# Output matrices of the experts issued by ScalarE, input matrices by the sync engine

**Profiler page.** How to read it: one execution, slowest core, us unless ns; L and a number is a source line. 1 busy time by engine, 2 the same in 40 slices (tenths; PEclk the granted TensorE clock), 3 DMA queues, 4 the chain that set the end, 5 groups by cost and what they waited for, 6 DMA issues and landing times.

```text
span 1212.4 us, 15083 instructions
## 1 busy us (share of the span) xinstructions
PE 1001.7 (83%) x5700; PEld 673.6 (56%) x5700; DVE 457.9 (38%) x835; ACT 318.5 (26%) x569; POOL 245.0 (20%) x356
## 2 busy tenths in 40 slices
PE   5999988888787886597999868798798878789288
PEld 4886874544443443476867455686454444345176
DVE  3348645120101011864399645445321111101484
ACT  3432213222112122323351433412221212112221
POOL 0002112232222211162100000012132222221135
PEclk9999997899989898698999979897899999999789
DMA  9524127999999996336212200006699999999601
GB/s 337 172 78 165 53 114 286 334 387 383 401 389 402 402 396 231 137 123 218 71 69 72 102 1 1 35 35 248 224 389 382 395 404 391 398 388 380 245 3 67
DMA packets 63743, 282.18 MB, mean 233 GB/s; under 512 B 17105, under 2 KB 20305, under 8 KB 47313
## 3 DMA queue, kind: packets, MB, share of 16 engines
q1 hardware_dynamic: 42752, 245.41, 52.5%
q0 software_dynamic: 11392, 21.00, 5.3%
q10 hardware_dynamic: 9552, 15.14, 3.4%
HBM read 275.23 MB, written 23.07 MB: 246 GB/s over the span
## 4 chain that ended last, share of the span: by engine, by line
PE 54%; DMA 28%; DVE 7%; issue 5%; ACT 4%; POOL 1%; SPq 1%; POOLq 0%; DVEq 0%
DMA wa<-in_e_w_in 26%; PE ps L1174 9%; PE ps L1063 9%; PE ps L1065 9%; PE ps L1064 9%; PE ps L1188 4%; PE ps L1038 2%; PE ps L1012 2%; PE ps L1166 2%; ACT C L805 1%; PE ps L1049 1%; PE ps L955 1%; PE ps L980 1%; PE ps L972 1%; PE ps L1158 1%
## 5 line engine op out<-in xcount | busy, mean ns | idle before, releaser
L1174 PE MATMUL ps<-wa,XT 128*64 128x256 f32 x1984 | 253.0, 413 | 78.9 <-DMA wa<-in_e_w_in 76.6
L1174 PEld LDWEIGHTS ps<-wa,XT 128*64 128x64 f32 x1984 | 155.6, 149 | 197.4 <-issue 145.9
L1548 DVE TENSOR_TENSOR XT<-XT,ps 128x128 f32<-128x128 f32 x64 | 18.4, 288 | 394.0 <-ACT XT L850 394.0
L1188 PE MATMUL ps<-wb,XT 128*64 128x512 f32 x496 | 119.7, 605 | 0.0
L565 POOL TENSOR_SCALAR rstd<-mv 128x1 f32<-128x1 f32 x20 | 26.3, 1313 | 396.8 <-DVE mv L1482 396.8
L846 ACT ACTIVATE XT<-ps 128x256 f32<-128x256 f32 x64 | 24.5, 383 | 294.5 <-PE ps L1174 294.5
L1038 PE MATMUL ps<-ident,X 128*128 128x128 f32 x192 | 32.6, 329 | 68.4 <-issue 42.3
L1065 PE MATMUL ps<-wb_r,XT_r 128*128 128x512 f32 x192 | 75.7, 394 | 0.0
L1551 DVE COPY B<-ps 64x512 f32<-64x512 f32 x64 | 44.4, 694 | 76.7 <-PE ps L1188 76.7
L1038 PEld LDWEIGHTS ps<-ident,X 128*128 128x128 f32 x192 | 27.6, 170 | 74.5 <-issue 54.3
L1063 PE MATMUL ps<-wb_r,C_r 128*128 128x512 f32 x152 | 60.7, 399 | 7.4 <-DVE XT_r L1469 3.8
(11 more groups left out here) (233 smaller groups left out, 1706.4 us busy)
## 6 DMA issues: line engine op xcount, KB each, us to landing
wa<-in_e_w_in SPq DMA_DIRECT2D x62, 2048.0 KB, 27.0
wb<-in_e_w_out SPq DMA_DIRECT2D x62, 1024.0 KB, 21.8
wa<-y_rows ACTq DMA_DIRECT2D x8, 1024.0 KB, 8.2
wa<-in_a_w_in SPq DMA_DIRECT2D x3, 2048.0 KB, 13.7
wa<-in_b_w_in SPq DMA_DIRECT2D x3, 2048.0 KB, 8.5
wa<-in_a_w_out SPq DMA_DIRECT2D x2, 2048.0 KB, 7.7
x_rows<-C ACTq DMA_DIRECT2D x8, 512.0 KB, 2.7
A<-in_e_w_in SPq DMA_DIRECT2D x2, 2048.0 KB, 9.2
```

The source lines that it names most:

```text
L1174: last = mm(ps[n * BLK:(n + 1) * BLK, 2 + k, 0:FF], XGT[k][:, c, :], tile[:, c, n * FF:(n + 1) * FF], start=(c == 0), stop=(c == KD - 1))
L1188: last = mm(ps[n * BLK:(n + 1) * BLK, 4 + 2 * k + n, :], HT[k][:, c, :], tile[:, c, n * BANK:(n + 1) * BANK], start=(c == 0), stop=(c == 1))
```

**Old kernel.**

- time, median of 3 runs: 1213.71 us (1210.83 to 1216.49)
- the profiled execution's own time: 1214.21 us
- span of its profile: 1212.4 us
- TensorE (PE) busy: 1001.7 us, 83%
- VectorE (DVE), ScalarE (ACT), GpSimd (POOL) busy: 457.9, 318.5, 245.0 us
- chain that ended last: PE, DMA: 54%, 28% of the span
- of it, waits for `wa<-in_e_w_in`: 26%
- idle time of TensorE ended by `wa<-in_e_w_in`: 76.6 us
- queue q1, of the sync engine: 245.41 MB
- mean rate of all DMA: 233 GB/s

**Reference program.**

```python
# top 1 of 4 groups, then top 2 of its 8 experts; gate is 0 for experts not chosen
for g in range(N_EGROUPS):
    h = jnp.einsum('td,edf->tef', xt, w_in_g[g])     # w_in: 1024 x 512 per expert, 2 MB
    a, b = jnp.split(h, 2, axis=-1)
    h = jax.nn.silu(a) * b * gate[:, g, :, None]
    out = out + jnp.einsum('tef,efd->td', h, w_out_g[g])   # w_out: 256 x 1024, 1 MB
```

**Modification.** The sync engine issues only input matrices from the fifth expert on. The output matrix of the expert that takes a ring slot next is issued by ScalarE, right behind its copy out of PSUM of the output product that used the slot last; ScalarE has waited for that product already. The loop of ScalarE ends one pass earlier, and that pass is written out, since the matrices of the last experts stand one tile further on. The first four output matrices and that of expert 28 are still the sync engine's.

```diff
@@ load_experts, sync engine
                 for j in range(RING):
                     e = sp.snap(it * RING + j)
                     before = sp.snap(it * RING + (l * NE + j + 1 - RING))
-                    sa, sb_ = (WA_E[l] + j) % RING, (WB_E[l] + j) % RING
+                    sa = (WA_E[l] + j) % RING
                     sp.wait_ge(wa_used, before)
                     sp.dma_start(wa[sa][:], e_w_in[l, bass.ds(e, 1)].rearrange(ROWS_OF_ONE, p=P)).then_inc(wa_full[sa], 16)
-                    sp.wait_ge(wb_used, before)
-                    sp.dma_start(wb[sb_], e_w_out[l, bass.ds(e, 1)].rearrange(ROWS_OF_ONE, p=P)).then_inc(wb_full[sb_], 16)
...
                 for e in range(ASIDE + 1, NE):
-                    nb = WB_E[l] + tile_of(e)
                     load_expert(l, e)
-                    load_wb(nb, wb[nb % RING], e_w_out[l, e].rearrange(ROWS_IN, p=P))
@@ blocks, ScalarE
                         if not (first and j == 0):
                             halves(wb_turn, 1 - k, (j - 1) % RING, scattered)
 
+                            slot = (WB_E[l] + j - 1) % RING
+                            if not static:
+                                e = act.snap(it * RING + (j + RING - 1))
+                                src = e_w_out[l, bass.ds(e, 1)].rearrange(ROWS_OF_ONE, p=P)
+                                act.dma_start(wb[slot], src).then_inc(wb_full[slot], 16)
+                            elif it * RING + j + RING - 1 < STREAMED:
+                                n = it * RING + j + RING - 1
+                                src = e_w_out[l, n + (n >= ASIDE)].rearrange(ROWS_IN, p=P)
+                                act.dma_start(wb[slot], src).then_inc(wb_full[slot], 16)
+
                 transposed(1, 0)
                 blocks(0)
                 blocks(1)
-                with act.Fori(2, NE // RING - 1) as it:
+                with act.Fori(2, NE // RING - 2) as it:
                     blocks(it)
+                blocks(NE // RING - 2)
                 blocks(NE // RING - 1)
```

**Estimate beforehand.** The prediction took weight transfers to bound both expert streams. Per layer, 5.3 us lost to delivery order less about 1 us regained at the stream's start made twice 4 us, so 1221 us, between 1209 and 1229.

**After the run.** The kernel now needs 2.8% more time.

The changed kernel takes 1246.57 us (median of 4 runs, 1242.55 to 1249.12) against 1212.62 us before (median of 4 runs): 1.0283 times as long, with a 95% interval of 1.0256 to 1.031. It is 34 us slower.

A forecast was written before the change was run, and what follows sets the result against it.

The forecast's parts named there:

- output matrices would be delivered ahead of input matrices: Experts' stream: some two output matrices (2.1 MB) more delivered whenever an input matrix lands, 5.3 us once per layer.
- weight transfers bind the experts' stretch before the change: Both expert streams: DMA engines busy throughout at 395 GB/s, about 8.9 us an expert; the last experts bound by TensorE.
- issuing an input matrix 3.5 us earlier buys nothing but backlog: Sync engine in the stream: input matrices issued about 3.5 us earlier, no gain with the DMA engines never idle.
- ScalarE has time for the issues: ScalarE in the stream: time to spare, so the 0.33 us of an issue costs nothing.
- an output matrix on a queue of its own lands after about 9 us: Output matrices in the stream: landing after 9 us where one queue took 21.7 us, roughly 12 us sooner.
- the input matrices so fall 5.3 us behind per layer: Stream of each layer: 2.1 MB at 395 GB/s makes TensorE fall 5.3 us behind, not won back in the last experts.
- it shares the engines at once, as the gathered rows already do: Output matrix on its own queue: served at once beside the backlog, like gathered rows that land in 8.6 us.
- the rows' 8.6 us: Gathered rows before the change: landing in 8.6 us beside the weights' backlog, the basis for estimating 9 us.
- two queues might bring 2 to 3% more bandwidth, the way to the other side: Some 200 us of each stream: 2% gives 8 us, 3% with half the shift 1206 us; chance of over 0.5% faster 0.15.

**Why the prediction was wrong.**

The prediction was 1221 us (1209 to 1229), slower by a little, because output matrices would be delivered ahead of input matrices. Measured were 1246.57 us. The direction was right, but by luck: another mechanism, which the prediction had counted at nothing, made most of the loss.

The main cause: the change gives the DMA engines a third busy queue, and busy queues are served the same number of packets, one each in turn. In the changed kernel the queues of SyncE, ScalarE and GpSimd were served 654, 652 and 652 packets between 280 and 320 us, so a turn, with one packet of 16 KB, one of 8 KB and one of the rows, takes 0.98 us. Each expert's gathered and scattered rows want 10 turns per engine, 9.8 us. That is more than the 8.96 us that an expert took before, and the kernel now goes at 9.99 us an expert. Gathers land after 36.9 us and not 8.6, and waits for them are 24% of the chain that ended last. In the first layer four trips round the ring of gathered rows, 16 experts, took 157.7 us (299.20 to 456.94). At 8.96 us each they would have taken 143.4, so this is 14.4 of the 15.9 us that the layer lost; the second lost 19.6. The second queue alone, with input matrices issued as late as before, took 1245.13 us, 2.5% more than before.

Point by point:

- That weight transfers bind the experts' stretch before the change: right. An input matrix was waited for 28 us at a time, with the DMA engines never idle.
- That issuing an input matrix 3.5 us earlier buys nothing but backlog: nearly right. With the earlier issue alone, all on one queue, the kernel took 1211.07 us, 0.9977 of before (0.996 to 0.9994), and matrices stood 30.2 us in the queue for 27.0.
- That ScalarE has time for the issues: right. It now waits 84.9 us for scatters, which it didn't before, but its issues don't stand on the chain.
- That an output matrix on a queue of its own lands after about 9 us, and the input matrices so fall 5.3 us behind per layer: missed. It landed after 22.6 us. It has 144 packets, 9 per engine (8 of data and a tiny one), and 9 turns are 8.8 us. But in the first experts of a layer, where TensorE is the limit, one is issued every 6.3 us. So a line forms, and it drains slowly: 29.6 us to landing for those issued between 280 and 320 us, 16.9 us between 420 and 440. The 5.3 us was large even by its own terms: landing 12 us sooner at one output matrix per 8.9 us puts 1.4 of them ahead, not two. Whether such an effect exists where output matrices do overtake is open. With input matrices in halves they landed after 10.5 us, and two queues were 10 us above one (1220.33 against 1209.99), but TensorE's idle time for input matrices was only 5 us longer.
- The step that failed is "it shares the engines at once, as the gathered rows already do". The prediction took the rows' 8.6 us as proof that a short transfer on its own queue is safe beside a backlog, and counted what the new queue takes in bytes, all from the input matrices. It takes turns, and takes them from the queue with the smallest packets. To see it, 10 turns of the rows had to be set against the turns per us that are there: 2.0 per us before, 1.02 after, for a need of 1.1 at the old pace. Two runs show it: with half-size packets of input matrices the two queues took 1220.33 us and gathers landed after 8.6 us; with the gathers left out, so that the rows want half of the turns, two queues took 1151.27 us and one 1155.56 us.
- That two queues might bring 2 to 3% more bandwidth, the way to the other side: not seen, 382 GB/s for 384 between 280 and 320 us.

The Trainium skill, page "DMA: Bandwidth & Descriptors", section "Queues, rings and completion order", says that each DMA engine goes round the queues that have work and changes over at packets. This trace agrees, with 654, 652 and 652 packets served in the same 40 us, of 16 KB, 8 KB and at most 4 KB. Its section "Issuing engines are not separate DMA queues" says that issuing from several engines saves only the time of issue on their sequencers. No gain from a second queue shows here beside that, 382 GB/s for 384, and the queue by itself cost 2.5% (1.0251 of before, 1.0221 to 1.0281).

**What to carry to other kernels.**

Before a transfer is moved to another queue, count turns and not only bytes: the packets per engine that the smallest-packet queue needs in one step of the loop, times the time of one packet from every busy queue. Where that reaches the time of a step, here 9.8 us against 8.96, a further busy queue makes the small transfers the bottleneck while the bandwidth looks unchanged. Large packets of the bulk transfers make a turn longer for everyone else. Splitting them gave most of the loss back here (1220.33 us for 1246.57), and all bulk in one queue avoided it (1211.07 us, with the same early issue).

**What the runs showed of the hardware.**

- Busy queues got equal numbers of packets, regardless of size: 16 KB, 8 KB and rows of 4 KB or less at 654, 652 and 652 packets in 40 us, and 752 and 752 of the two weight queues where the rows asked for fewer. A longer backlog inside one queue (input matrices 30.2 us to landing for 27.0) didn't touch another's time to landing (8.6 us both times).
- Gathers of 4 KB rows cost much more than their bytes. Without the 28 of a layer, some 3.7 MB, the one-queue kernel's experts took 239.2 us (206.80 to 445.99) and not 269.2, and the rate between 320 and 360 us rose from 398 to 425 GB/s: the whole kernel was 4.65% faster (ratio 0.9535, 0.9502 to 0.9568), where the bytes at 395 GB/s make 9 us a layer. The stretch of the one-queue kernel without the gathers (us, busy us and instructions of the engines, granted clock, DMA share, GB/s); with two queues and without the gathers it is 427 GB/s:

```profile
320.00:360.00 40.00, 33.92 (x264) 18.55 (x262) 4.91 (x10) 8.70 (x20) 6.26 (x15) 1.00 1.01 425
```

- The weights' own packets went slower beside the gathers: from 280 to 320 us q1 took 91.0% of the engines' time for 14.02 MB before, and 96.6% for 16.40 MB in the one-queue kernel without gathers, so a MB took 10% longer beside them.
- The DMA share reads 1.01 in all of them, at 384 as at 427 GB/s. A full share doesn't say that the engines are at their best rate. What in the gathers slows them (reading single rows from HBM, or writing into 64 partitions) wasn't tried.
